# Latent attention's head sums from a high and a low part of the squares

**Profile.** The page is one execution under the profiler, slowest core; times in us unless marked ns, Lnnn a source line. Parts: engine busy times, 40 slices in busy tenths (PEclk is TensorE's granted clock), DMA queues, the critical chain, the costliest instruction groups (busy, mean ns, idle before and its releaser), DMA issues.

```text
span 2421.8 us, 36380 instructions
## 1 busy us (share of the span) xinstructions
PE 2359.3 (97%) x15466; PEld 1877.7 (78%) x15466; DVE 1189.0 (49%) x1464; ACT 782.4 (32%) x1213; POOL 1127.7 (47%) x771
## 2 busy tenths in 40 slices
PE   7999999999999989999999999999999999999999
PEld 6888888667779768878888887888778876756677
DVE  7911111564285364577667665333454216655521
ACT  4233331433322122253444441001333015564411
POOL 4477762333234278577777763343742220023221
PEclk9999999999999999999999999999999999999999
DMA  5233322101201056432222225222213122010024
GB/s 200 74 100 114 105 96 61 35 27 53 61 19 30 21 185 191 129 87 80 87 79 79 87 91 189 105 87 70 53 44 113 44 56 54 1 27 10 2 67 125
DMA packets 208251, 189.83 MB, mean 78 GB/s; under 512 B 16714, under 2 KB 186929, under 8 KB 207834
## 3 DMA queue, kind: packets, MB, share of 16 engines
q1 hardware_dynamic: 208090, 187.51, 24.6%
HBM read 141.31 MB, written 45.13 MB: 77 GB/s over the span
## 4 chain that ended last, share of the span: by engine, by line
PE 88%; DVE 5%; POOL 3%; ACT 2%; issue 1%; DMA 1%; SPq 0%; POOLq 0%; DVEq 0%; ACTq 0%
PE gp L1258 8%; PE gp L1260 8%; PE gp L1259 8%; PE sm L1803 3%; PE sm L1802 3%; PE sm L1804 3%; PE gp L1802 3%; PE gp L1803 3%; PE gp L1804 3%; PE gp L1909 3%; PE gp L1925 2%; PE gp L1387 2%; PE gp L1389 2%; PE gp L1388 2%; PE sm L1420 2%; PE gp L1420 2%
## 5 line engine op out<-in xcount | busy, mean ns | idle before, releaser
L966 POOL CAST w_hi<-w_raw 128x1024 fp32r<-128x1024 f32 (+1 forms) x97 | 106.2, 1095 | 698.2 <-PE gp L1260 332.2
L968 POOL TENSOR_TENSOR w_lo<-w_raw,w_hi 128x1024 fp32r<-128x1024 f32 (+1 forms) x105 | 284.9, 2713 | 8.3 <-ACT w_hi L2335 0.5
L1258 PE MATMUL gp<-h_hi,w_hi 128*128 128x512 f32 x672 | 267.6, 398 | 0.0
L1260 PE MATMUL gp<-h_hi,w_lo 128*128 128x512 f32 x672 | 262.4, 390 | 0.0
L1259 PE MATMUL gp<-h_lo,w_hi 128*128 128x512 f32 x672 | 262.1, 390 | 0.0
L1258 PEld LDWEIGHTS gp<-h_hi,w_hi 128*128 128x128 f32 x672 | 126.6, 188 | 30.4 <-issue 4.9
L1259 PEld LDWEIGHTS gp<-h_lo,w_hi 128*128 128x128 f32 x672 | 126.6, 188 | 28.2 <-issue 2.4
L1260 PEld LDWEIGHTS gp<-h_hi,w_lo 128*128 128x128 f32 x672 | 126.5, 188 | 26.8
L1175 POOL TENSOR_TENSOR w_lo<-w_sum,w_hi 128x512 fp32r<-128x512 f32 x66 | 95.7, 1449 | 46.2 <-ACT w_hi L2394 46.2
L2800 DVE TENSOR_TENSOR_SCAN sb_run<-sb_keep,ones_row 128x128 f32<-128x128 f32 (+7 forms) x32 | 74.1, 2355 | 84.8 <-POOL sb_keep L1013 84.8
L2559 ACT ACTIVATE att_s<-att_s,small 128x1024 f32<-128x1024 f32 (+7 forms) x128 | 98.8, 774 | 5.3 <-DVE small L3283 4.9
(11 more groups left out here) (636 smaller groups left out, 6401.0 us busy)
## 6 DMA issues: line engine op xcount, KB each, us to landing
w_raw<-in_w_in SPq DMA_DIRECT2D x67, 512.0 KB, 4.0
gate_in<-gates_spill SPq DMA_DIRECT2D x30, 512.0 KB, 4.4
gates_spill<-gate_out SPq DMA_DIRECT2D x28, 512.0 KB, 6.0
w_raw<-in_w_up SPq DMA_DIRECT2D x22, 512.0 KB, 4.9
up_raw<-in_w_up SPq DMA_DIRECT2D x22, 512.0 KB, 5.0
g_spill<-hid SPq DMA_DIRECT2D x22, 512.0 KB, 2.6
g_stage<-g_spill SPq DMA_DIRECT2D x22, 512.0 KB, 4.4
w_raw<-in_w_down SPq DMA_DIRECT2D x22, 512.0 KB, 3.6
```

The lines of the kernel that those rows point to most:

```text
L966: pool.tensor_copy(w_hi[:, t % 2, 0:n], w_raw[:, t % 2, 0:n]).then_inc(s["w_high"], 1)
L968: pool.tensor_tensor(w_lo[:, t % 2, 0:n], w_raw[:, t % 2, 0:n], w_hi[:, t % 2, 0:n].bitcast(F32), ALU.subtract).then_inc(s["w_split"], 1)
L1258: pe.matmul(o, wh, hi[:, k0 + k, c], start=(k == 0), stop=False)
L1260: mm = pe.matmul(o, wl, hi[:, k0 + k, c], start=False, stop=(k == n - 1))
```

**Old kernel.**

| | before |
|---|---|
| time, median of 3 | 2422.04 us (2421.61 to 2422.79) |
| profiled execution: time, span | 2423.49 us, 2421.8 us |
| TensorE matmul busy | 2359.3 us, 97% |
| VectorE busy | 1189.0 us, 49% |
| ScalarE busy | 782.4 us, 32% |
| GpSimd busy | 1127.7 us, 47% |

**Computes.**

```python
def rmsnorm(t, gain):
    return t * lax.rsqrt(jnp.mean(t * t, axis=-1, keepdims=True) + EPS) * gain

def latent_attention(...):
    q = jnp.matmul(rmsnorm(c_q, q_c_gain), w_uq)        # 1024 x 8 x (64 + 32)
    kv = jnp.matmul(rmsnorm(c_kv, kv_c_gain), w_ukv)    # 1024 x 8 x (64 + 64)
    q_nope = rmsnorm(q[..., :64], qn_gain)              # head sums: kind "q"
    q_rope = rmsnorm(q[..., 64:], qr_gain)              # head sums: kind "r"
    k_nope = rmsnorm(kv[..., :64], kn_gain)             # head sums: kind "k"
    ...                                                 # rope, causal softmax, product with v
```

**Patch.** For keys and queries ScalarE squares the tile twice: into `hsq_hi`, a tile of the single-pass type, and then into `hsq` as before. GpSimd subtracts the first from the second and writes the difference over `hsq` as `hsq_lo`. TensorE sums both parts with single-pass matmuls, four in place of two full float32 ones. Rope rows stay as they were. GpSimd does the four key subtractions ahead of its last split of query weights and the causal mask, and the four query subtractions behind the mask.

```diff
+        hsq_lo = at("hsq_lo", [P, 2, T], FR, H0)
+        hsq_hi = [at(f"hsq_hi{z}", [P, T], FR, o) for z, o in enumerate((H0 + 16 * K, X0 + 4 * K))]
...
+            def square_low(i):
+                pool.wait_ge(s["hsq_high"], past["hsq_high"] + i + (1 if i < 4 else -1))
+                pool.wait_ge(s["hn_sq"], i + 1)
+                pool.tensor_tensor(hsq_lo[:, i % 2, :], hsq[:, i % 2, :], hsq_hi[i % 2][:, :].bitcast(F32), ALU.subtract) \
+                    .then_inc(s["hsq_low"], 1)
+
             pool.wait_ge(s["at_s"], 2 * UNITS)
+            for i in range(4):
+                square_low(i)
             pool.wait_ge(s["w_split"], T_UQ + 1)
             split_weights(T_UQ + 1)
             wait.after(pool.memset(causal[:, :], 0.0))
             pool.affine_select(out=causal[:, :], ...)
+            for i in range(6, 10):
+                square_low(i)
...
             def head_sums(i):
                 kind = NORMED[i][1]
-                pe.wait_ge(s["hn_sq"], i + 1)
+                if kind == "r":
+                    pe.wait_ge(s["hn_sq"], i + 1)
+                else:
+                    pe.wait_ge(s["hsq_low"], past["hsq_low"] + i + (1 if kind == "k" else -1))
                 if i >= 2:
                     pe.wait_ge(s["hn_rt"], i - 1)
                 for half in range(2):
-                    mm = pe.matmul(bank(head_bank(i) + half), (quad_ones if kind == "r" else head_ones)[:, :],
-                                   hsq[:, i % 2, HALF * half:HALF * half + HALF], start=True, stop=True)
+                    c, o = slice(HALF * half, HALF * half + HALF), bank(head_bank(i) + half)
+                    if kind == "r":
+                        mm = pe.matmul(o, quad_ones[:, :], hsq[:, i % 2, c], start=True, stop=True)
+                    else:
+                        pe.matmul(o, head_ones_r[:, :], hsq_hi[i % 2][:, c], start=True, stop=False)
+                        mm = pe.matmul(o, head_ones_r[:, :], hsq_lo[:, i % 2, c], start=False, stop=True)
                 mm.then_inc(s["hn_ss"], 1)
...
+                    if LATENT[n][0] != "r":
+                        act.activation(hsq_hi[i % 2][:, :], raw_tile(*LATENT[n]), ACT.Square).then_inc(s["hsq_high"], 1)
                     act.activation(hsq[:, i % 2, :], raw_tile(*LATENT[n]), ACT.Square).then_inc(s["hn_sq"], 1)
```

More of the change, by code:

```diff
@@ L190 @@
     "gs_c21": ("sg_root", 1), "gs_c12": ("sg_normed", 1), "tq_sum": ("x_t", 16), "tq_high": ("h_ready", 16),
-    "tq_split": ("tok_root", 4), "nsq_high": ("sg_mixed", 4), "out_halves": ("rk_yc", 2), "mid_in3": ("bias_out", 16), "rope_in0": ("rk_rstd", 2), "rope_in1": ("rk_var", 2),
+    "tq_split": ("tok_root", 4), "nsq_high": ("sg_mixed", 4), "hsq_high": ("rk_sig", 4), "hsq_low": ("rk_bonus_p", 2), "out_halves": ("rk_yc", 2), "mid_in3": ("bias_out", 16), "rope_in0": ("rk_rstd", 2), "rope_in1": ("rk_var", 2),
 }
```

**After the run.** The edit cost 0.73% of the run time.

| | before | after |
|---|---|---|
| time, median | 2422.41 us (4 runs, 2421.61 to 2424.72) | 2440.09 us (4 runs, 2437.69 to 2442.58) |
| ratio to before, 95% interval | | 1.0073 (1.0058 to 1.0088) |
| profiled execution: time, span | 2423.49 us, 2421.8 us | 2437.69 us, 2436.0 us |
| TensorE matmul busy | 2359.3 us | 2357.5 us |
| ScalarE busy | 782.4 us | 790.0 us |

The kernel is slower by 0.73%, 17.7 us in the medians. The execution that was profiled is the fastest of the four, 14.2 us above the one before.

The account below looks back on a forecast made before the run. TensorE, in order and nearly always busy, was taken as the bound. Keys 6.9 us late, queries about 1.7 and 1.6 us more, together +10 us at the second attention, plus 2 us for the clock: 2434 us, range 2427 to 2441.

Parts of the forecast that it names:

- The way to the other side: Rival for the head sums: subtractions hide behind products of neighbouring tiles, 6.4 us stay saved, 2416 us; faster by over 0.2%: 0.06.
- the keys: Key head sums: square, subtraction, sum and root become one serial chain; the fourth sum ends 6.9 us late.
- the queries: Query head sums: first two pairs of sum and wait cost about 1.7 us net, last two sums 1.6 us more.
- the clock: TensorE around the change: new gaps of some 3 to 4 us each may lower its clock; 2 us added.
- The latency of a sum: Ahead of each changed sum: a ScalarE square of 1.05 us and a GpSimd subtraction of 2.35 make it ready 3.4 us later.
- The sums were to free 6.4 us: Eight changed key and query sums on TensorE: 0.92 us each in place of 1.72, freeing 8 x 0.8 = 6.4 us.

**Why the prediction was right, and which terms were mis-sized.**

The main cause: TensorE works its queue in order, and each head sum of keys and queries now stands behind a second square on ScalarE and a subtraction on GpSimd, so that TensorE idles 14.8 us ahead of six of the sums, where it had idled 0.4 ahead of all of them together. The stretch from the first key product to the second attention grew from 52.17 to 65.09 us. It was taken apart step by step: the cheaper sums alone, with the low part left out, made it 48.10 us; with the second square back it was 52.68; with the subtraction and TensorE's wait for it, 65.09. So the sums give 4.1 us, the second square takes 4.6 and the subtraction 12.4. That it is the wait, and not the work, one run shows: with all eight subtractions made but TensorE not waiting for them, the stretch was 54.00 us and the time 2424.82 us.

Point by point:

- The forecast was slower, at 2434 us in a range of 2427 to 2441; measured were 2440.09 us. The mechanism was as said: sums ready later, covered by too little other work, and an attention behind that has no slack (the part behind the stretch differs by 0.4 us between the two traces). The way to the other side, subtractions that hide behind neighbouring products, did not come: of the eight sums only the second key's started without a wait. That the time fell into the range was partly luck: it lies 0.9 us inside it, the same kernel run once more had a median of 2441.72 us, outside it, and the terms for the keys, the queries and the clock were all too small.
- The latency of a sum was taken as 3.4 us more, a square of 1.05 and a pass of GpSimd of 2.35 us. From the square's start to the sum's it went from 1.09 us, at the fourth key of the kernel before, to 4.80 at the third and 4.54 at the fourth key of the kernel after, 3.7 and 3.4 us more. At the third key the subtraction took 2.63 us, in the mean of eight 2.41. The Trainium skill, in "GPSIMD Engine Reference", section 3.1, puts a two-operand pass of GpSimd at 1.96 times VectorE's time; this case's traces agree, 2.41 us beside 1.22 for VectorE's subtraction over the same shape.
- The keys were stepped through one by one and put at +6.9 us up to the end of the last key sum. That sum ended 19.7 us behind the first key product before (2138.52 - 2118.81) and 28.2 us after (2147.88 - 2119.72): +8.5. The queries were put at +3.3 us and took the other 4.5 of the 12.9. With products that nothing reads in all gaps, and the clock at 1.00, the last key sum ended 27.8 us behind the first key product, and the two parts were +8.1 and +4.3 us. So most of the miss is not clock: the links were priced some 2 us too low in all. At the third key the hand-overs and the longer pass make 0.3 us of it; the rest was not taken apart.
- The sums were to free 6.4 us of TensorE, eight times 0.8, and the rival forecast of 2416 us had them saved as a whole. The price was nearly right: with the cheaper sums alone TensorE was busy 5.9 us less. But the stretch became only 4.1 us shorter, as TensorE, being earlier, idled 1.8 us more: 0.8 for ScalarE's copy of a value tile, 0.5 for the last query's square and 0.8 more for the DMA of the rope rows, less 0.4 ahead of the fourth key sum. With the waits of the change back, the first scores no longer wait for that DMA.
- The clock was given 2 us. In proportion this is the term that was off most: the same changed kernel, traced twice, took 65.09 and 70.05 us for the stretch, at granted clocks of 0.95 and 0.85. With products that nothing reads in all gaps the clock stayed at 1.00 there and the time was 2435.50 us, so some 5 us of the median is clock. Without that term the sum stood at 2432 us, and the kernel with the clock given back came out at 2435.5.

**What to carry to other kernels.**

A cheaper instruction on the busiest engine pays only where its inputs are ready in time: count the new hand-overs ahead of it. If the engine works in order and stands there, they cost what no product queued ahead of them covers, and a low load of the helper engine (here GpSimd, busy 25.3 of 65.1 us) says nothing. Where such a link sits in a ring of root, square and sum, multiply it by the turns. And time that a cheaper instruction frees is not yet time saved: here 5.9 us of TensorE became 4.1 us of the stretch, as the engine ran into the next waits. Last, a gap in TensorE costs more than its length where the clock falls behind it, and here it did so in one execution and not in another (65.09 and 70.05 us), so one trace is not enough to size it.

**What the runs showed of the hardware.**

A gap of 3.03 us ahead of the first key sum was followed by products 0.43 us apart in one execution of the changed kernel, and a gap of 3.02 us by products 0.23 us apart in another. The sum's first matmul in either:

```profile
2124.08 0.80 PE L2016 MATMUL sm<-hsq_hi,head_ones_r 128*128 128x512 f32 x1 [3.03 <-POOL hsq_lo L1213]
```

```profile
2127.36 0.50 PE L2016 MATMUL sm<-hsq_hi,head_ones_r 128*128 128x512 f32 x1 [3.02 <-POOL hsq_lo L1213]
```

The executions had the same instructions; a lower clock does not follow from the gap's length alone. Behind the stretch the clock differed as well: over 26 us of the attention, 14 us behind its end, the changed kernel was granted 0.93 in the former execution and 1.00 in the latter, and 0.87 in a run in which products that nothing reads filled the gaps of the key sums alone.

VectorE and GpSimd hold each other up. In the run in which TensorE did not wait for the subtractions, a product of two SBUF tiles on VectorE met a subtraction on GpSimd. VectorE's instruction of the kernel before, then VectorE's and GpSimd's of that run:

```profile
2158.27 1.22 DVE L3351 TENSOR_TENSOR q_rope<-q_rope,cos_t 128x1024 f32<-128x1024 f32 x1
```

```profile
2155.93 3.12 DVE L3370 TENSOR_TENSOR q_rope<-q_rope,cos_t 128x1024 f32<-128x1024 f32 x1
```

```profile
2155.57 2.40 POOL L1213 TENSOR_TENSOR hsq_lo<-hsq,hsq_hi 128x1024 fp32r<-128x1024 f32 x1 [2.07 <-ACT hsq L2625]
```

The same instruction took 3.12 in place of 1.22 us and ended 1.08 us after the subtraction (2159.05 against 2157.97), nearly as if it had begun only then, while GpSimd's pass kept its usual time. The Trainium skill says in "GPSIMD Engine Reference", section 1, that GpSimd shares its SBUF interface with VectorE and contends with instructions of two SBUF inputs; this trace agrees, at a price of 1.9 us here. The other way round, in the first of the two traces of the changed kernel two subtractions on GpSimd began 0.3 and 0.4 us before the end of a VectorE subtraction of two SBUF tiles; they took 2.50 and 2.62 us, the other six 2.34 to 2.37. The second of these pairs, VectorE first:

```profile
2134.86 1.22 DVE L3351 TENSOR_TENSOR cq_lo<-c_q,cq_hi 128x1024 fp32r<-128x1024 f32 x1
```

```profile
2135.66 2.62 POOL L1213 TENSOR_TENSOR hsq_lo<-hsq,hsq_hi 128x1024 fp32r<-128x1024 f32 x1 [6.00 <-ACT hsq L2627]
```
